# Convolution projections of channel blocks 3 to 7 as 2x2 block quads with seven products instead of eight

## The diff under test

For j from 3 to 7 the stacked pair (`gc`, `xa`), called X, and the pair (`za`, `gb`), called Z, are each taken as a 2x2 block matrix: two channel blocks by two halves of the 1024 model dimensions. Two token groups of 512 and the same two halves make the other 2x2 matrix. Their product (a quad; 20 in all, two per pair and j) is formed from seven block products of four matmuls of 128x512 each (Strassen's method in Winograd's form), not eight. The block sums of the input (`TH`, four for each token half, 128 x 4 x 512) are formed once, two of them on VectorE and two on GpSimd, between the convolutions of blocks 0 to 2. The block sums of the weights (`SW`, four for each pair, 128 x 4 x 128) are formed on GpSimd. ScalarE copies three of the products (PSUM to PSUM or to SBUF), and VectorE adds two of them to others. ScalarE forms the first tap of the convolution. The two halo tokens get matmuls of their own, and the `k` and `vt` projections of the memory run between quads 3 and 4.

```diff
+QUADS = [(kind, j, h) for j in range(3, 8) for kind in ("X", "Z") for h in range(2)]
+PRODUCTS = []
+for _n in range(NQ):
+    PRODUCTS += [(1, _n), (5, _n)]
+    if _n not in (0, 4):
+        PRODUCTS.append((4, _n - 1))
+    PRODUCTS += [(6, _n), (2, _n), (3, _n), (7, _n)]
+    if _n in (3, NQ - 1):
+        PRODUCTS.append((4, _n))
...
+        def pe_late_halo(e, j):
...
+            for m, kind in enumerate(("gc", "xa")):
+                for k in range(8):
+                    ins = e.matmul(out=psf[7][:, 2 * m:2 * m + 2], lhsT=wblk[:, BNO[kind, j] % NSLOT, k, :],
+                                   rhs=hT[:, k, 0:2], start=(k == 0), stop=(k == 7))
...
+        def pe_block(e, bank, lhs, rhs, first):
+
+            for k in range(4):
+                ins = e.matmul(out=psf[bank][:, :], lhsT=lhs[:, k, :], rhs=rhs[:, k, :], start=(first and k == 0),
+                               stop=(k == 3), skip_group_check=True)
+            ins.then_inc(s_pr, 1)
...
+        def pe_q5(e, n):
+            kind, j, h = QUADS[n]
+            if n == 0:
+                e.wait_ge(s_of["gb"], 12)
+            if n == 1:
+                e.wait_ge(s_hTd, len(ON_DVE))
+            if n >= 2:
+                e.wait_ge(s_c12, n - 1)
+            e.wait_ge(s_lf, 4 * (n // 2) + 1)
+            if n < 2:
+                e.wait_ge(s_t, 2 * n + 1)
+            pe_block(e, QB[n % 2][2], SW[:, n // 2 % 2, 0, :, :], TH(1, h), True)
+
+        def pe_q4(e, n):
+            kind, j, h = QUADS[n]
+            e.wait_ge(s_c22, n + 1)
+            if n < 2:
+                e.wait_ge(s_t3, 2 * n + 2)
+            pe_block(e, QB[n % 2][1], WB(n, 1, 1), TH(4, h), False)
...
-            for j in range(3, 8):
-                if j == 4:
-                    pe_kv(e)
-                for c in range(5):
-                    pe_wide(e, "gc", j, c)
-                    pe_wide(e, "xa", j, c)
...
+            for n in range(NQ):
+                kind, j, h = QUADS[n]
+                if (kind, h) == ("X", 0):
+                    pe_late_halo(e, j)
+                pe_q1(e, n)
+                pe_q5(e, n)
+                if n not in (0, 4):
+                    pe_q4(e, n - 1)
+                pe_q6(e, n)
+                pe_q2(e, n)
+                pe_q3(e, n)
+                pe_q7(e, n)
...
+        def act_tap(e, j, tg):
...
+            e.activation(out=cc(j, tg), in_=yrow(j)[:, tg * 512:tg * 512 + 512], func=AF.Copy,
+                         scale=convw[:, j * 3:j * 3 + 1]).then_inc(s_tap, 1)
...
+        def dve_th(e, no, h):
...
+            if no == 1:
+                e.tensor_tensor(out=TH(1, h), in0=HB(0, 2 * h + 1), in1=HB(0, 2 * h), op=ALU.subtract).then_inc(s_t, 1)
+            else:
+                e.wait_ge(s_t, 2 * h + 1)
+                e.tensor_tensor(out=TH(2, h), in0=HB(1, 2 * h + 1), in1=TH(1, h), op=ALU.subtract).then_inc(s_t, 1)
...
+        def dve_q22(e, n):
+            kind, j, h = QUADS[n]
+            e.wait_ge(s_pr, PNO[7, n])
+            e.wait_ge(s_e5, n + 1)
+            if kind == "Z":
+                e.wait_ge(s_gbc, same_before(j, 2 * h + 1))
+            out = E5Q[:, n % 2, :] if kind == "X" else gbs[:, 1, :]
+            e.tensor_tensor(out=out, in0=psf[QB[n % 2][1]][:, :], in1=E5Q[:, n % 2, :], op=ALU.add).then_inc(s_c22, 1)
...
@@ DVE, blocks 0 to 2, then the quads
                 for tg in range(4):
                     dve_conv(e, j, tg)
...
+                    if (j, tg) in ((0, 3), (1, 1)):
+                        dve_th(e, 1, j)
+                    if (j, tg) in ((1, 0), (2, 0)):
+                        dve_th(e, 2, j - 1)
...
+            for n in range(NQ):
+                kind, j, h = QUADS[n]
+                if n > 0:
+                    dve_q22(e, n - 1)
+                    if QUADS[n - 1][0] == "X":
+                        dve_y22(e, n - 1)
+                if (kind, h) == ("X", 0):
+                    if j > 3:
+                        dve_taps(e, j - 1, 3)
+                        dve_gated(e, j - 1, 3)
+                        dve_gated(e, j - 1, 2)
+                    dve_late_yh(e, j)
+                if (kind, h) == ("X", 1):
+                    dve_y21(e, n - 1)
+                    dve_taps(e, j, 0)
+                if (kind, h) == ("Z", 0):
+                    dve_taps(e, j, 1)
+                    dve_y21(e, n - 1)
+                if (kind, h) == ("Z", 1):
+                    dve_gated(e, j, 1)
+                    dve_taps(e, j, 2)
+                    dve_gated(e, j, 0)
+                dve_q12(e, n)
...
+        def pool_th(e, no, h):
+
+            if no == 3:
+                e.wait_ge(s_t, 2 * h + 1)
+                e.tensor_tensor(out=TH(3, h), in0=HB(1, 2 * h + 1), in1=HB(0, 2 * h + 1), op=ALU.subtract).then_inc(s_t3, 1)
+            else:
+                e.wait_ge(s_t, 2 * h + 2)
+                e.tensor_tensor(out=TH(4, h), in0=HB(1, 2 * h), in1=TH(2, h), op=ALU.subtract).then_inc(s_t3, 1)
+
+        def pool_sums(e, p):
...
+            if p >= 2:
+                e.wait_ge(s_pr, PNO[7, n - 3])
...
+            e.tensor_tensor(out=S[:, 0, :, :], in0=WB(n, 1, 0), in1=WB(n, 1, 1), op=ALU.add).then_inc(s_lf, 1)
+            e.tensor_tensor(out=S[:, 2, :, :], in0=WB(n, 0, 0), in1=WB(n, 1, 0), op=ALU.subtract).then_inc(s_lf, 1)
+            e.wait_ge(s_lf, 4 * p + 1)
+            e.tensor_tensor(out=S[:, 1, :, :], in0=S[:, 0, :, :], in1=WB(n, 0, 0), op=ALU.subtract).then_inc(s_lf, 1)
+            e.wait_ge(s_lf, 4 * p + 3)
+            e.tensor_tensor(out=S[:, 3, :, :], in0=WB(n, 0, 1), in1=S[:, 1, :, :], op=ALU.subtract).then_inc(s_lf, 1)
...
@@ GpSimd, gi counts j = 0, 1, 2 and then the pairs of j = 3 to 7
-                if half == 1:
+                if j < 3:
                     for tg in range(4):
                         pool_mix(e, j, tg)
                 if gi == 0:
                     pool_rs(e, 17)
                     pool_rs(e, 18)
+                if gi == 1:
+                    pool_th(e, 3, 0)
+                    pool_th(e, 4, 0)
+                    pool_th(e, 3, 1)
+                if gi == 2:
+                    pool_th(e, 4, 1)
+                    pool_sums(e, 0)
+                if j >= 3:
+                    p = 2 * (j - 3) + half
+                    if p < NQ // 2 - 1:
+                        pool_sums(e, p + 1)
+                    if half == 0 and j > 3:
+                        pool_mix(e, j - 1, 3)
+                        pool_mix(e, j - 1, 2)
+                    if half == 1:
+                        pool_mix(e, j, 1)
+                        pool_mix(e, j, 0)
```

More of the change, by code:

```diff
@@ L90, with same_before, xquads, zquads @@
 GROUPS += u_groups(6) + u_groups(7)
-GW = 410
-def last_group(kind, j):
-    return (kind, j, 4 if kind in ("gc", "xa") and j >= 3 else 3)
+QUADS = [(kind, j, h) for j in range(3, 8) for kind in ("X", "Z") for h in range(2)]
+NQ = len(QUADS)
+QBLOCKS = {"X": ("gc", "xa"), "Z": ("za", "gb")}
+PRODUCTS = []
[6 more added lines that the diff above has]
+        PRODUCTS.append((4, _n))
+PNO = {p: n + 1 for n, p in enumerate(PRODUCTS)}
+NPQ = len(PRODUCTS)
+GATED = [(j, tg) for j in range(3) for tg in range(4)] + [(j, tg) for j in range(3, 8) for tg in (1, 0, 3, 2)]
+GPOS = {g: n for n, g in enumerate(GATED)}
+def same_before(j, tg):
+    n = GPOS[j, tg] - 1
+    while n >= 0 and GATED[n][1] % 2 != tg % 2:
+        n -= 1
+    return n + 1
+def xquads(n):
+    return len([1 for kind, j, h in QUADS[:n] if kind == "X"])
+def zquads(n):
+    return n - xquads(n)
 GNO = {g: n for n, g in enumerate(GROUPS)}
 KNO = {}
-for _k in ("gc", "xa", "za", "gb", "zb", "v", "u", "k", "vt", "M", "O"):
+for _k in ("gc", "xa", "za", "gb", "zb", "v", "u", "M", "O"):
     for _n, _g in enumerate([g for g in GROUPS if g[0] == _k]):
@@ L237, in build_program @@
         onesw = ccv[:, 0, :]
+        ar.off = x1_off
+        SW = ar.alloc([2, 4, 4, 128], BF16)
+        E5Q = ar.alloc([2, 512], F32)
+        U2Q = ar.alloc([2, 512], F32)
         ar.off = x1_off
@@ L327, in dst_of @@
             return mT, (i - 17) * 128, 0, 128
-        s_ident, s_grow, s_gmem, s_gx = sem("ident"), sem("grow"), sem("gmem"), sem("gx")
-        s_convw, s_lng, s_lnb, s_bsb = sem("convw"), sem("lng"), sem("lnb"), sem("bsb")
+        s_ident, s_grow = sem("ident"), sem("grow")
+        s_convw, s_late = sem("convw"), sem("late")
         s_wsb, s_tril, s_gfin = sem("wsb"), sem("tril"), sem("gfin")
-        s_x = [sem("x%d" % n) for n in range(8)] + [sem("mem%d" % n) for n in range(2)]
+        s_x = [sem("x%d" % n) for n in range(4)] + [sem("mem%d" % n) for n in range(2)]
         s_wb = [sem("wb%d" % n) for n in range(NSLOT)]
@@ L406, in build_program @@
         ABANK, BBANK, CBANK = 6, 7, 4
+        QB = ((0, 1, 2), (3, 4, 5))
         SPB = (3, 4, 5)
@@ L457, in pe_piece @@
                 ins.then_inc(s_mm, 1)
[L459 to L469, removed]
         def pe_hsum(e):
@@ L492, in pe_halo @@
                 ins.then_inc(s_halo, 1)
```

(152 more changed lines are left out.)

266 lines of the change are left out of this document (196 added, 70 removed).

## The computation

```python
h = rms_norm(x, norm_mix_g)
proj = h @ w_in                                  # (B, S, 7*1024)
gb, gc, xa, za, u, v, zb = jnp.split(proj, ...)
a = gb * causal_depthwise_conv(gc * xa, conv_w)  # width 3, per channel
a = a * jax.nn.silu(za)
bo = chunked_spatial_gating(gelu(u), gelu(v), ...) * jax.nn.silu(zb)
x = x + jnp.concatenate([a, bo], axis=-1) @ w_out
x = x + memory_cross_attention(rms_norm(x, norm_x_g), rms_norm(mem, norm_mem_g), w_q, w_kv, w_xo)
return rms_norm(x, norm_final_g)
```

## Baseline

| what | value |
|---|---|
| time, median of 3 runs | 676.27 us (675.91 to 676.53) |
| the profiled execution | 676.47 us, span of its slowest core 674.8 us |
| TensorE matmul busy | 657.0 us, 97% of the span |
| VectorE busy | 405.0 us, 60% |
| ScalarE busy | 299.8 us, 44% |
| GpSimd busy | 214.9 us, 32% |
| TensorE in the chain that ended last | 92% |
| granted TensorE clock, by core | 0.996 to 0.998 |

### Profiler output for the unedited kernel

How to read it: one execution, slowest core, us unless ns; L and a number is a source line. 1 busy time by engine, 2 the same in 40 slices (tenths; PEclk the granted TensorE clock), 3 DMA queues, 4 the chain that set the end, 5 groups by cost and what they waited for, 6 DMA issues and landing times.

```text
span 674.8 us, 11840 instructions; the slowest of 8 cores (673.3 to 674.8 us)
## 1 busy us (share of the span) xinstructions
PE 657.0 (97%) x3630; PEld 328.5 (49%) x3630; DVE 405.0 (60%) x876; ACT 299.8 (44%) x632; POOL 214.9 (32%) x283
## 2 busy tenths in 40 slices
PE   6999999999999999999999999999999999999994
PEld 2765444576455454554444444444444444444442
DVE  3674687541645537333446677678875865765656
ACT  4762343242322223222477777761435435335444
POOL 2000265230214123010256665672623323323200
PEclk9999999999999999999999999999999999999998
DMA  8992268960095930509084040045236454455303
GB/s 206 228 274 34 34 82 124 151 96 5 1 142 84 149 64 1 78 3 161 11 127 61 1 66 13 1 91 161 62 111 157 110 140 125 109 142 126 79 16 126
DMA packets 57103, 63.30 MB, mean 94 GB/s; under 512 B 33617, under 2 KB 39889, under 8 KB 57042
## 3 DMA queue, kind: packets, MB, share of 16 engines
q0 software_dynamic: 17632, 27.56, 27.7%
q1 hardware_dynamic: 39120, 34.39, 18.3%
q10 hardware_dynamic: 290, 0.59, 0.3%
HBM read 74.10 MB, written 8.39 MB: 122 GB/s over the span
## 4 chain that ended last, share of the span: by engine, by line
PE 92%; DMA 4%; DVE 1%; issue 1%; ACT 1%; DVEq 0%; SPq 0%; ACTq 0%
PE ps L437 36%; PE ps L630 10%; PE ps L467 10%; PE ps L589 8%; PE ps L538 8%; PE ps L610 7%; PE ps L566 4%; DMA sb_mixT<-x 4%; PE ps L503 2%; PE ps L552 1%; PE ps L525 1%; PE ps L517 1%; PE ps L418 1%; PE ps L454 1%; DVE sb_regB L1151 0%
## 5 line engine op out<-in xcount | busy, mean ns | idle before, releaser
L437 PE MATMUL ps<-sb_regA,sb_regB 128*128 128x512 bf16 x1160 | 263.4, 378 | 0.0
L437 PEld LDWEIGHTS ps<-sb_regA,sb_regB 128*128 128x128 bf16 x1160 | 110.3, 97 | 123.8 <-issue 0.2
L880 ACT ACTIVATE sb_regB<-ps 128x512 bf16<-128x512 f32 (+1 forms) x85 | 48.5, 572 | 105.7 <-PE ps L467 49.4
L1604 POOL TENSOR_TENSOR sb_mixT<-sb_mixT,sb_regB 128x512 bf16<-128x512 bf16 x32 | 37.0, 1155 | 140.7 <-DVE sb_regB L1234 136.1
L880 ACT ACTIVATE sb_mixT<-ps 128x512 bf16<-128x512 f32 x64 | 38.2, 597 | 85.4 <-PE ps L437 85.4
L467 PE MATMUL ps<-sb_regA,sb_regB 128*128 128x410 bf16 x400 | 70.2, 336 | 0.0
L1227 DVE SCALAR_TENSOR_TENSOR sb_regB<-sb_regB,sb_convw 128x512 bf16<-128x512 bf16 x56 | 59.1, 1056 | 6.2 <-DVE sb_regB L1223 0.5
L589 PE MATMUL ps<-sb_regB,sb_regA 128*128 128x512 bf16 x256 | 58.0, 379 | 0.0
L610 PE MATMUL ps<-sb_regB 128*128 128x512 bf16 x248 | 56.3, 379 | 1.0 <-DVE sb_regA L1321 0.9
L538 PE MATMUL ps<-sb_wout,sb_regA 128*128 128x512 bf16 x256 | 56.6, 379 | 0.0
L467 PEld LDWEIGHTS ps<-sb_regA,sb_regB 128*128 128x128 bf16 x400 | 38.7, 97 | 30.8
(11 more groups left out here) (167 smaller groups left out, 852.1 us busy)
## 6 DMA issues: line engine op xcount, KB each, us to landing
sb_regB<-w_in POOLq DMA_DIRECT2D x48, 256.0 KB, 5.8
sb_mixT<-x SPq DMA_DIRECT2D x16, 512.0 KB, 7.4
sb_regA<-x SPq DMA_DIRECT2D x12, 512.0 KB, 4.0
out<-sb_regA SPq DMA_DIRECT2D x10, 512.0 KB, 2.7
sb_wout<-w_kv POOLq DMA_DIRECT2D x4, 1024.0 KB, 12.3
sb_wout<-w_out POOLq DMA_DIRECT2D x4, 1024.0 KB, 10.4
sb_wout<-w_qt POOLq DMA_DIRECT2D x1, 2048.0 KB, 20.1
sb_wout<-w_xo POOLq DMA_DIRECT2D x1, 2048.0 KB, 19.0
```

The source lines that it names most:

```text
L437: ins = e.matmul(out=ps[:, :], lhsT=wblk[:, slot, k, :], rhs=hT[:, k, 2 + tg * 512:2 + (tg + 1) * 512], start=(k == 0), stop=(k == 7))
L880: e.activation(out=out, in_=psf[n % 3][:, 0:width], func=func).then_inc(s_of[g[0]], 1)
L1604: e.tensor_tensor(out=mix, in0=mix, in1=gbc[:, tg % 2, :], op=ALU.mult).then_inc(s_a, 1)
```

## A guess before measuring

The prediction took TensorE to bound the stage, its matmuls running back to back. From 676.3 us it took 11 for less TensorE work and added 18 for the entry and 3 within the quads: about 686 us, range 670 to 697.

## Timing with the edit

The kernel now needs 3.7% more time.

The changed kernel takes 701.54 us (median of 4 runs, 700.72 to 702.02) where the kernel before takes 676.4 us beside it: a ratio of 1.0369, 95% interval 1.0356 to 1.0381, about 25 us slower. The prediction had the direction, and with 686 us less than half of the size. Some executions of any of these kernels, the one before included, are longer by a lower granted clock on the cores of one die or both; they are left out of every time and ratio here, which for the run with GpSimd's work reordered leaves two executions of four.

A forecast was written before the change was run, and what follows sets the result against it.

The forecast's parts named there:

- the entry: Passage from block 2 into the quads: TensorE idles about 18 us, at least 9, awaiting GpSimd's first weight sum.
- the clock behind it: TensorE's clock after the idle stretch at the start of the quads: the prediction gave it no term.
- the waits within the quads: Inside the quads: GpSimd slows VectorE, whose late sums hold up product 4 now and then; 3 us over the stage.
- TensorE's saving: Blocks 3 to 7: quads at 127.1 us plus halo matmuls replace 142.9 us of matmuls, about 11 us less work.
- the halo matmuls: 80 short matmuls for the halo tokens: up to 5.3 us, at 66 ns each with its weight load.
- the price of that contention: VectorE inside the quads: two taps take 2.38 us beside a GpSimd product and 1.60 alone.
- The prediction's way to a faster kernel: GpSimd's large sums run well below 4 us, overlapping blocks 1 and 2: entry some 3 us, time 669; faster 0.20.

## Looking back

### Why the direction was right and the size wrong

The main cause of the measured outcome is the block sums: with every sum cut to 16 columns, the same 560 matmuls, the weight loads early and the first weight sum ahead of block 2's products, the kernel took 667.69 us, and as changed it takes 701.54. The loads and the order alone, with every sum whole, gained 4.7 of these 33.9 us (697 us). TensorE's own gain was there: 155.0 us of the stage became 141.6 (144.8 without the sums, less 3.2 of waits), a gain of 13.4 us. Against it the changed kernel has 33.0 us of TensorE waits in that stage, and 4.9 us in which the work itself ran longer: 179.5 - 141.6 - 33.0. The sum, -13.4 + 33.0 + 4.9 = 24.5 us, is the difference of the stage. The prediction had the same terms as -11, 18 + 3 and nothing: three of its steps failed, the size of the entry, the clock behind it, and the size of the waits within the quads. Net of the saving they make 24.5 where the forecast had 10, so 14.5 of the 15.5 us by which it was short.

- TensorE's saving was predicted as 11 us and measured as 13.4. The difference is mostly the halo matmuls, priced at up to 5.3 us from short matmuls of 128 columns: they took about 2, as sixteen of them stand 0.4 us ahead of the next line where the clock is full.
- The entry was predicted as an idle stretch of 18 us, because the first weight sum stands behind four input sums in GpSimd's one queue. The mechanism was right: with GpSimd's input sums alone cut away the kernel took 687.0 us, 14.5 less. The term was mis-sized: 23.4 us. The large sums took 3.74 to 4.51 us, as estimated from the 1.15 us of a quarter of the columns. What the step left out is that VectorE is stopped beside them. Two taps that take 1.60 us alone took 6.01, so that three of block 2's four convolutions were still to be done when GpSimd came back, and its four products took from 121.5 to 133.4 us, where the prediction's sum leaves them about 6 us. The first weight sum ended at 138.2 us and not at 132. The prediction had the price of that contention in its rows (2.38 against 1.60 us) and used it for the quads only.
- The clock behind the idle stretch was not in the sum. TensorE worked at the 1.2 GHz level (granted clock 0.50, from about 118 to 144 us); three groups of four matmuls took 1.87 us and not 1.03, and eight took 2.86 start to start and not 1.73, together 3.6 us. The other 1.3 of the 4.9 us no run isolates. By an estimate it is the matmuls running out ahead of each wait: four count 1.03 us where a wait follows and 0.87 where the next ones follow, and the stage has 16 waits against 7 without the sums, some 1.4 us.
- The waits within the quads were predicted as 3 us and measured as 9.5. With the weight sums of all later pairs cut to 16 columns they were 2.2 us and the kernel 8.0 us faster. The prediction had VectorE near 13 us of work in 13 us and named product 4 as the one that would wait, and product 4's own waits were 4.8 us. The step that failed is the size: it was not worked out from the places of the held-up taps in VectorE's program, ahead of the addition that product 4 needs, and the other waits of the stage had no price: 1.7 us for ScalarE's copies, 1.4 for a weight load and 0.8 for a weight sum.
- The prediction's way to a faster kernel was that GpSimd's large sums run well below 4 us each, so that the entry costs some 3 us. They took 3.74 to 4.51.

A rival reading of the profile, that the late weight load at the entry cost 10.6 us, fell: with the load issued early that wait was 0.4 us, the wait for the weight sum grew from 12.4 to 19.7, and the time stayed at 700.8 us. That the quads lose the time by themselves, by their evictions and hand-overs, fell too: without the sums 3.2 us of waits were left. And the order of GpSimd's work is only part of the cause: with the weight sum first and the input sums last the kernel took 697 us, since the same work then delayed another input and the next loads (3.5 + 6.6 + 7.9 us). A version that hides all sums would gain about the 8.8 us by which the run without them was below the kernel before (676.45 - 667.69); this is an estimate, and such a version was not tried.

### What to carry to other kernels

A method that saves matmuls pays in additions, and the price is set by the engines that make them: count them in the queue where they stand, with every load and every later sum behind them, not as busy time over the stage. Work that one engine does in a stretch where another is already at its pace (VectorE needed 3.43 of TensorE's 3.45 us for each token group of blocks 0 to 2) moves everything behind it. Where a wait names an engine, ask what the next wait would be once this one is gone: here the named wait went and the time did not.

### What the runs showed of the hardware

- A GpSimd addition of two SBUF operands holds up a VectorE instruction with two SBUF operands until it ends: in the changed kernel the VectorE product of two columns took 2.88 us beside a large sum and 0.15 where no sum ran. The other way round, GpSimd's product of 512 columns took 1.94 us and not 1.15 beside VectorE's input sum of 2048, which had begun first. A VectorE addition with one operand in PSUM took 0.68 us beside a GpSimd sum, as without one.
- GpSimd's subtraction of 128 x 2048 bf16 values took 3.74 to 4.51 us, VectorE's 1.22 where it ran free. For an addition of 2048 fp32 columns the Trainium skill, page "GPSIMD Engine Reference", section "3.1 Elementwise — side-by-side cycle accounting", has 4497 ns for GpSimd and 2293 ns for VectorE: the trace is near it for GpSimd, and with bf16 VectorE was faster than that.
- In the 10.6 us without work TensorE's granted clock fell to half, and the work of 2.3 us between the two long waits did not bring it back: it was 0.50 from 118 to 144 us.
